# The dense pass of an expert layer: one-hot rows in two bytes, weights in three two-byte parts

## The diff under test

The pieces hold 8 tokens in place of 4, so there are 32 in each half, and there are 2 buffers of one-hot rows in place of 3. The one-hot rows are two-byte values with the token as the innermost index. The weight is split into three two-byte parts (`d_sp`) whose sum stands for it; VectorE multiplies `oh_b` by all three parts (`oh_w`), and ScalarE's `ow` is gone. TensorE makes three products for each token, summed in PSUM. Pieces go to PSUM banks 4 and 0 in turn. Each piece is copied out by one `we` of the same 512 columns as before, where one copy took two pieces. The counter is repeated 8 times in a two-byte tile, and the small tiles move to the space of constants that are no longer used. The weights by which the list is spread are adapted.

```diff
-    NTOK = 4
+    NTOK = 8
     NPIECE = 2 * P // NTOK
-    NEV = NPIECE // 2
-    OHR, VRR = 3, 3
+    OHR, VRR = 2, 3
+    WBANK = (4, 0)
...
-        if stage in ("oh", "dy", "d_ab"):
-            return 0, {"oh": 2.2, "dy": 1.3, "d_ab": 0.9}[stage]
+            return {"dm": 3.2, "wm": 2.4, "d_T": 0.7}[stage], 0
+        if stage in ("oh", "dy", "d_ab", "d_sp"):
+            return 0, {"oh": 5.8, "dy": 1.3, "d_ab": 1.5, "d_sp": 0.9}[stage]
...
                 def wm(ps, half, p):
 
                     o = (2 * ps + half) * NPIECE + p
-                    pe.wait_ge(ow_d, o + 1)
-                    if p % 2 == 0:
-                        pe.wait_ge(we_d, NT_D + o // 2)
+                    pe.wait_ge(oh_d, NT_D + o + 1)
+                    if o >= 2:
+                        pe.wait_ge(we_d, NT_D + o - 1)
+                    if half and p == 0:
+                        pe.wait_ge(dy_d, 2)
                     for a in range(NTOK):
-                        c = (p % 2 * NTOK + a) * NB
-                        ins = pe.matmul(pb[:, 4, c:c + NB], oh_a[o % OHR][:, a, :], oh_b[o % OHR][:, a, :],
-                                        start=True, stop=True)
+                        for x in range(3):
+                            ins = pe.matmul(pb[:, WBANK[o % 2], a * NB:(a + 1) * NB], oh_a[o % OHR][:, :, a],
+                                            oh_w[o % OHR][:, x, :, a], start=(x == 0), stop=(x == 2))
                     ins.then_inc(wm_d, 1)
...
-                def ow(ps, half, p):
-
-                    o = (2 * ps + half) * NPIECE + p
-                    j, t0 = divmod(p * NTOK, P)
-                    act.wait_ge(oh_d, NT_D + o + 1)
-                    for a in range(NTOK):
-                        b = oh_b[o % OHR][:, a, :]
-                        ins = act.activation(b, b, ACT.Copy, scale=dT[:, j, 2, t0 + a:t0 + a + 1])
-                    ins.then_inc(ow_d, 1)
...
+                def d_sp(ps, j):
+
+                    dve.wait_ge(we_d, 2 * ps + j + 1)
+                    step(dve.tensor_tensor(w_rest, pb[:, WBANK[j], 2 * P:3 * P], dT[:, j, 2, :], ALU.subtract))
+                    step(dve.tensor_copy(dT[:, j, 3, :], w_rest))
+                    step(dve.tensor_tensor(dT[:, j, 4, :], w_rest, dT[:, j, 3, :], ALU.subtract))
...
-                    shape = [P, NTOK, NK]
-                    dve.tensor_tensor(oh_a[o % OHR], iota[:].unsqueeze(1).to_broadcast(shape),
-                                      dT[:, j, 0, t0:t0 + NTOK].unsqueeze(2).to_broadcast(shape), ALU.is_equal)
-                    shape = [P, NTOK, NB]
-                    dve.tensor_tensor(oh_b[o % OHR], iota[:, half * NB:(half + 1) * NB].unsqueeze(1).to_broadcast(shape),
-                                      dT[:, j, 1, t0:t0 + NTOK].unsqueeze(2).to_broadcast(shape), ALU.is_equal
-                                      ).then_inc(oh_d, 1)
+                    shape = [P, NB, NTOK]
+                    steps[0] += 1
+                    dve.tensor_tensor(oh_b[o % OHR], iota8[:, half * NB:(half + 1) * NB, :],
+                                      dT[:, j, 1, tok].unsqueeze(1).to_broadcast(shape), ALU.is_equal).then_inc(dve_s, 1)
+                    shape = [P, NK, NTOK]
+                    dve.tensor_tensor(oh_a[o % OHR], iota8, dT[:, j, 0, tok].unsqueeze(1).to_broadcast(shape), ALU.is_equal)
+                    dve.wait_ge(dve_s, steps[0])
+                    shape = [P, 3, NB, NTOK]
+                    dve.tensor_tensor(oh_w[o % OHR], oh_b[o % OHR].unsqueeze(1).to_broadcast(shape),
+                                      dT[:, j, 2:5, tok].unsqueeze(2).to_broadcast(shape), ALU.mult).then_inc(oh_d, 1)
```

More of the change, by code:

```diff
@@ L180, in build @@
     NB = NK // 2
-    NTOK = 4
+    NTOK = 8
     NPIECE = 2 * P // NTOK
-    NEV = NPIECE // 2
-    OHR, VRR = 3, 3
+    OHR, VRR = 2, 3
+    WBANK = (4, 0)
+    assert NPIECE % 2 == 0 and NTOK * NB == 512
     NT_D = 2 * len(PASSES)
@@ L478, in dense @@
             put(j + 2, "d_cp", ps, j)
-        at = 3
+            put(j + 3, "d_sp", ps, j)
+        at = 4
         for half in range(2):
@@ L482, in dense @@
                 put(at + p, "oh", ps, half, p)
-                put(at + p, "ow", ps, half, p)
                 put(at + p + 1, "wm", ps, half, p)
-                if p % 2:
-                    put(at + p + 1, "we", ps, half, p // 2)
+                put(at + p + 1, "we", ps, half, p)
             at += NPIECE + 2
@@ L500, in cost @@
         if stage in ("dm", "wm", "d_T"):
-            return {"dm": 3.2, "wm": 1.2, "d_T": 0.7}[stage], 0
-        if stage in ("oh", "dy", "d_ab"):
-            return 0, {"oh": 2.2, "dy": 1.3, "d_ab": 0.9}[stage]
+            return {"dm": 3.2, "wm": 2.4, "d_T": 0.7}[stage], 0
+        if stage in ("oh", "dy", "d_ab", "d_sp"):
+            return 0, {"oh": 5.8, "dy": 1.3, "d_ab": 1.5, "d_sp": 0.9}[stage]
         g = args[0] if args else LASTG
@@ L831, in build @@
         DO0 = DV0 + VRR * D
-        OHN = NTOK * (NK + NB)
-        oh_a = [R[:, DO0 + k * OHN:DO0 + k * OHN + NTOK * NK].rearrange("p (t a) -> p t a", t=NTOK) for k in range(OHR)]
-        oh_b = [R[:, DO0 + k * OHN + NTOK * NK:DO0 + (k + 1) * OHN].rearrange("p (t b) -> p t b", t=NTOK)
+        OHN = NTOK * (NK + 3 * NB) // 2
+        oh_a = [R[:, DO0 + k * OHN:DO0 + k * OHN + NTOK * NK // 2].bitcast(BF16).rearrange("p (a t) -> p a t", t=NTOK)
                 for k in range(OHR)]
-        DT0 = DO0 + OHR * OHN
-        dT = R[:, DT0:DT0 + 6 * P].rearrange("p (j x t) -> p j x t", j=2, x=3)
-        assert DT0 + 6 * P <= 22592
+        oh_w = [R[:, DO0 + k * OHN + NTOK * NK // 2:DO0 + (k + 1) * OHN].bitcast(BF16).rearrange(
+            "p (x b t) -> p x b t", x=3, t=NTOK) for k in range(OHR)]
+        OB0 = DO0 + OHR * OHN
+        oh_b = [R[:, OB0 + k * NB * NTOK // 2:OB0 + (k + 1) * NB * NTOK // 2].bitcast(BF16).rearrange(
+            "p (b t) -> p b t", t=NTOK) for k in range(OHR)]
+        assert OB0 + OHR * NB * NTOK // 2 <= 22592
+        gf16 = gf[:].bitcast(BF16)
+        dT = gf16[:, 0:10 * P].rearrange("p (j x t) -> p j x t", j=2, x=5)
+        w_rest = gf[:, 5 * P:6 * P]
+        iota8 = mixw[:].rearrange("p g c -> p (g c)").bitcast(BF16)[:, 0:NK * NTOK].rearrange("p (a t) -> p a t", t=NTOK)
         ab_f = [R[:, DO0 + j * OHN:DO0 + j * OHN + 2 * P].rearrange("p (x k) -> p x k", x=2) for j in range(2)]
@@ L913, in build @@
         y_out = [sem("y_out0"), sem("y_out1")]
-        oh_d, ow_d, wm_d, we_d, dm_d, dy_d = (sem(x) for x in ("oh_d", "ow_d", "wm_d", "we_d", "dm_d", "dy_d"))
+        oh_d, wm_d, we_d, dm_d, dy_d = (sem(x) for x in ("oh_d", "wm_d", "we_d", "dm_d", "dy_d"))
         HN_COPIED = [PH * GN + 1, PH * GN + 2]
@@ L1666, in d_turn @@
                     pe.wait_ge(w_d, ENDS[t] // GRP)
-                    if k:
-                        pe.wait_ge(we_d, k)
                     for x in range(3):
                         src = ab_f[j][:, x, :] if x < 2 else gw[:, t % NI, :]
-                        ins = pe.transpose(pb[:, 4, x * P:(x + 1) * P], src, ident[:])
+                        ins = pe.transpose(pb[:, WBANK[j], x * P:(x + 1) * P], src, ident[:])
                     ins.then_inc(wm_d, 1)
@@ L1693, in dm @@
                             pe.wait_ge(dy_d, 2)
-                        pe.wait_ge(we_d, NT_D + NEV * (2 * ps + half + 1))
+                        pe.wait_ge(we_d, NT_D + NPIECE * (2 * ps + half + 1))
                     pe.wait_ge(wu_in[u % VRR], vr_in(u))
@@ L1974, in d_cp @@
                     act.wait_ge(wm_d, k + 1)
-                    act.activation(dT[:, j].rearrange("p x t -> p (x t)"), pb[:, 4, 0:3 * P], ACT.Copy).then_inc(we_d, 1)
-                def ow(ps, half, p):
-                    o = (2 * ps + half) * NPIECE + p
-                    j, t0 = divmod(p * NTOK, P)
-                    act.wait_ge(oh_d, NT_D + o + 1)
-                    for a in range(NTOK):
-                        b = oh_b[o % OHR][:, a, :]
-                        ins = act.activation(b, b, ACT.Copy, scale=dT[:, j, 2, t0 + a:t0 + a + 1])
-                    ins.then_inc(ow_d, 1)
+                    act.activation(dT[:, j, 0:3].rearrange("p x t -> p (x t)"), pb[:, WBANK[j], 0:3 * P], ACT.Copy
+                                   ).then_inc(we_d, 1)
                 def we(ps, half, e):
-                    o = (2 * ps + half) * NEV + e
-                    act.wait_ge(wm_d, NT_D + 2 * o + 2)
+                    o = (2 * ps + half) * NPIECE + e
+                    act.wait_ge(wm_d, NT_D + o + 1)
                     if o == 0:
@@ L1994, in we @@
                         act.wait_ge(dm_d, NB * (2 * ps + half))
-                    j, t0 = e // (NEV // 2), e % (NEV // 2) * 2 * NTOK
-                    act.activation(dw[j][:, :, t0:t0 + 2 * NTOK], pb[:, 4, :].rearrange("p (t b) -> p b t", b=NB),
+                    j, t0 = divmod(e * NTOK, P)
+                    act.activation(dw[j][:, :, t0:t0 + NTOK], pb[:, WBANK[o % 2], :].rearrange("p (t b) -> p b t", b=NB),
```

(17 more changed lines are left out.)

## What the kernel has to compute

```python
u = peer_u[idx]
a = jax.nn.gelu(jnp.einsum('cd,chkd->chk', xc, u).astype(jnp.float32), approximate=False)
v = peer_v[idx]
return jnp.einsum('chk,chkd->cd', (g * a).astype(v.dtype), v).astype(xc.dtype)
```

## Baseline

| | |
|---|---|
| Median of 3 runs | 3594.57 us |
| Profiled execution | 3613.5 us, span 3611.7 us |
| TensorE busy | 2777.2 us (77%) |
| VectorE busy | 2637.8 us (73%) |
| GpSimd busy | 2275.2 us (63%) |
| ScalarE busy | 1209.3 us (33%) |
| Read from HBM | 1230.09 MB, 349 GB/s over the span |

### One profiled run, no edit

One profiled execution on the slowest core, in us unless ns is written; L12 is line 12 of the kernel. 1 busy time (PEld: TensorE's weight loads), 2 busy tenths in 40 slices (PEclk: granted clock), 3 DMA queues, 4 the chain that ended last, 5 costly groups with the idle time before them and its releaser, 6 DMA issues. The chain is left out here.

```text
span 3611.7 us, 35714 instructions
## 1 busy us (share of the span) xinstructions
PE 2777.2 (77%) x10994; PEld 1761.8 (49%) x10994; DVE 2637.8 (73%) x6158; ACT 1209.3 (33%) x2077; POOL 2275.2 (63%) x1942
## 2 busy tenths in 40 slices
PE   7896598799985987777997964246798786768885
PEld 4665445576554544433443443246654346654433
DVE  2218778797678988777898898877766778675565
ACT  2112342431233543243321243237641126751111
POOL 0006644677556667867877667766677676677774
PEclk9898696778997987887998985568899998879997
DMA  6359997999999999989999999899999999999998
GB/s 153 102 168 367 347 301 232 334 375 382 366 377 364 358 374 373 353 298 362 364 382 396 408 373 371 325 371 351 344 386 409 409 409 392 353 365 409 409 409 352
DMA packets 426308, 1261.81 MB, mean 349 GB/s; under 512 B 61063, under 2 KB 106791, under 8 KB 426106
## 3 DMA queue, kind: packets, MB, share of 16 engines
q0 software_dynamic: 276480, 1006.76, 73.1%
q1 hardware_dynamic: 141701, 247.01, 20.0%
q10 hardware_dynamic: 7936, 5.77, 0.5%
HBM read 1230.09 MB, written 29.29 MB: 349 GB/s over the span
## 5 line engine op out<-in xcount | busy, mean ns | idle before, releaser
L981 POOL DMA_INDIRECT ubuf<-in_peer_u_dram,idx x1088 | 1289.6, 1185 | 888.4 <-issue 304.3
L2432 DVE CUSTOM_DVE_ANT_0 ubuf<-ubuf,hnf 128x1024 f32<-128x1024 f32 x946 | 1141.5, 1222 | 257.4 <-DMA ubuf<-in_peer_u_dram,idx 204.6
L993 POOL DMA_INDIRECT vbuf<-in_peer_v_dram,idx x832 | 982.4, 1181 | 430.8 <-issue 216.1
L1744 PE MATMUL pY<-ident,vbuf 128*128 128x128 f32 x3904 | 635.0, 318 | 469.4 <-ACT vbuf L2029 363.3
L1744 PEld LDWEIGHTS pY<-ident,vbuf 128*128 128x128 f32 x3904 | 537.8, 166 | 618.1 <-ACT vbuf L2029 416.8
L2029 ACT ACTIVATE vbuf<-vbuf,gw 128x1024 f32<-128x1024 f32 x488 | 549.0, 1141 | 565.2 <-DMA vbuf<-in_peer_v_dram,idx 503.3
L2453 DVE SCALAR_TENSOR_TENSOR acc<-vbuf,gw,acc 128x1024 f32<-128x1024 f32 x344 | 442.1, 1285 | 78.4 <-DMA vbuf<-in_peer_v_dram,idx 67.1
L1698 PE MATMUL pb<-R 128*128 128x512 f32 x1024 | 478.0, 617 | 3.2 <-issue 3.2
L1593 PE MATMUL pb<-R 128*128 128x256 f32 (+2 forms) x1152 | 364.1, 477 | 8.7 <-DMA R<-in_w_in_dram 4.9
L1698 PEld LDWEIGHTS pb<-R 128*128 128x128 f32 x1024 | 197.2, 200 | 219.8 <-issue 218.6
L1593 PEld LDWEIGHTS pb<-R 128*128 128x128 f32 x1152 | 222.0, 194 | 140.3 <-issue 91.7
(11 more groups left out here) (265 smaller groups left out, 2777.2 us busy)
## 6 DMA issues: line engine op xcount, KB each, us to landing
R<-in_peer_v_dram SPq DMA_DIRECT2D x128, 512.0 KB
R<-in_w_in_dram SPq DMA_DIRECT2D x12, 2048.0 KB
R<-in_w_in_dram SPq DMA_DIRECT2D x24, 1024.0 KB
R<-in_w_query_dram SPq DMA_DIRECT2D x24, 1024.0 KB
ubuf<-in_peer_u_dram,idx POOLq DMA_INDIRECT x1088
vbuf<-in_peer_v_dram,idx POOLq DMA_INDIRECT x832
R<-in_w_out_dram SPq DMA_DIRECT2D x12, 1024.0 KB
R<-in_x_prompt_dram SPq DMA_DIRECT2D x16, 512.0 KB, 9.8
```

The lines of the kernel that those rows point to most:

```text
L981: pool.indirect_dma_start(out=ubuf[:, n % RING, :], out_offset=None, in_=peer_u[0], in_offset=bass.IndirectOffsetOnAxis(ap=idx[:, t % NI, ...
L993: pool.indirect_dma_start(out=vbuf[:, v % RING, :], out_offset=None, in_=peer_v[0], in_offset=bass.IndirectOffsetOnAxis(ap=idx[:, t % NI, ...
L1744: ins = pe.matmul(pYt[:, c, :], vbuf[:, v % RING, c * P:(c + 1) * P], ident[:], start=(first and c % 4 == 0), stop=(last and c % 4 == 3), ...
L2432: dve.tensor_tensor_reduce(ubuf[:, n % RING, :], ubuf[:, n % RING, :], hn, 1.0, 0.0, ALU.mult, ALU.add, dots[:, q % 2, n % GRP:n % GRP + 1 ...
```

## On the chip

Change in run time: +1.3%.

The changed kernel takes 3638.77 us (median of 9 runs, 3631.52 to 3656.33) against 3595.12 us (10 runs) of the kernel before on the same chip: ratio 1.0128, 95% interval 1.0106 to 1.0149. It is slower by about 46 us by that ratio (44 by the two medians), where about 30 us of gain were forecast.

The account below looks back on a forecast made before the run. No engine was full in the two stretches; the ring of handovers held them, row transfers next. VectorE and TensorE unchanged, half of 61 us, some 30 us, comes off: 3,565 us, range 3,530 to 3,615.

Parts of the forecast that it names:

- ScalarE's share and one handover fewer in the ring, plus two banks: In the two piece stretches: the whole gain, with ScalarE's scaling (about 135 us in both) removed; not expected to come off whole.
- the ring: In the two piece stretches, pieces pass from VectorE to ScalarE to TensorE and back, with no engine full.
- half of 61 us: Both stretches would be 61 us shorter at 408 GB/s; half was taken, some 30 us.
- coarser pieces: With VectorE 77 to 80% busy, a reason to take only half of the 61 us in the two stretches.
- The gain that was counted: Some 30 us in the two piece stretches, from ScalarE's removed scaling, one handover fewer and two banks.
- the row transfers are the next limit: In the two stretches, row transfers at 352 and 359 GB/s cap the gain; 408 GB/s would make them 61 us shorter.
- VectorE's term: Building four tokens' weights: about 1.03 us before, about 1.07 us after at 0.70 ns per two-byte element; no change.
- The slower case: Spread-out weight loads cost some 0.2 us per pass, 300 us against 168, filling TensorE: about 3,635 us; slower had chance 0.20.

## Looking back

### Why the prediction was wrong

**Main cause, shown.** The pieces doubled to 8 tokens, and the whole product block of a piece, 24 passes (matmuls) of TensorE or about 3 us, stands in the slot of its copy-out `we`, that is, in the same step of the fixed list; before, the 4 tokens of one piece stood there, about 1.3 us. ScalarE runs its queue in order: it waits at the copy-out before it scales the next gathered rows, so TensorE transposes these rows later, their buffers come free later, and GpSimd issues the next gathers later. In the two stretches of pieces ScalarE's idle time before the copy-outs rose from 131 to 309 us, GpSimd's wait for a buffer from 76 to 124 us, and in the first stretch the same bytes came at 327 in place of 352 GB/s. With the copy-out put one slot later and nothing else changed (the passes, the two buffers and the weights of the list as in the changed kernel), the ratio to the kernel before fell from 1.0128 to 1.0023. In the kernel before, two 4-token blocks joined in the copy-out's slot, with four-byte passes and the scaling as they were, cost 1.22% by themselves; a part of that can be VectorE's, whose buffers this returns later.

**The step that failed.** The prediction took "ScalarE's share and one handover fewer in the ring, plus two banks" as pure gain and expected half of 61 us. It put nothing for the wait of the copy-out on a block twice as large, and named coarser pieces only as a reason to take half. It counted busy time by engine and never looked at what stands behind the block in ScalarE's queue. The second bank couldn't help either: the copy-out waited for the block of its own slot, so the two banks weren't used to let one piece be multiplied while the other was copied. One slot later they were. The second bank even brought a wait of its own: it holds the dense products of the first half, and the first block of the second half waits until VectorE has taken them out, once, with TensorE idle for 10.7 us. The kernel with the copy-out one slot later has this wait too, at ratio 1.0023, so it isn't the main cause; what it costs wasn't separated.

**The gain that was counted is small.** With ScalarE's 512 scalings left out and nothing else changed, the kernel before took 3572.72 in place of 3578.15 us, ratio 0.9976: 5 to 9 us, not 30. ScalarE was busy 172 of 258 us in the first stretch, yet this work held up little. That the row transfers are the next limit, as the prediction had it, fits the traces but wasn't tested: with the copy-out one slot later the DMA engines stood at 0.98 and 0.96, at 365 and 356 GB/s. The 408 GB/s of the dense stretch, from which the 61 us were worked out, were reached with streamed rows among the gathers and not in any stretch of pieces run here at 8 tokens (327 to 368).

**VectorE's term was right.** Expected were 0.70 ns for each two-byte element, about 2.1 us a piece; it took 424 + 689 + 950 = 2,063 ns. That two-byte operands run a two-input operation at twice the rate of four-byte ones is also what the Trainium skill's page "VectorE: DVE Perf Modes", section "The perf-mode tier table", states; the trace agrees, with 689 ns for 1,024 two-byte elements and for 512 four-byte ones.

**TensorE was mis-sized, but that isn't the cause.** Expected was 0.32 us a token; it was 198.1/512 = 0.39. The values 16 bytes apart cost it: with the same counts and values side by side the passes took 77.4 us in all. But that kernel was still 0.7% slower than the one before, while with the slow passes kept and only the copy-out moved the ratio was 1.0023.

**The slower case had nearly the right time for the wrong reason.** The prediction's own slower case gave 3,635 us, from weight loads of 0.2 us for each pass that fill TensorE with 300 us. The passes took 198 us, TensorE was busy 228 of 278 us in the first stretch, and the same passes with the copy-out later cost almost nothing. That the measured 3,638.77 us lies so near it is luck.

**The clock goes along with the order.** In the two stretches it fell from 0.81 and 0.83 to 0.63 and 0.62 with the change, rose to 0.76 and 0.72 when the copy-out alone moved one slot later, and fell to 0.72 and 0.57 in the kernel before with two pieces' blocks joined. It doesn't set the time alone: with values read side by side it was 0.75 and 0.76 and the kernel 0.7% slower; with the products of the first weight part alone it was 0.73 and 0.70 and the kernel level with the one before. How much of the 46 us the longer transposes add to the wait wasn't separated: no run held the clock while it changed the order.

**Two short blocks that weren't alike.** Side-by-side reads gave back less than half of what the first weight part alone did, although the passes' busy time is about the same, 77.4 and 73.1 us. Read from ScalarE's side the two differ: its copy-out began a median of 3.57 us after the first pass of the block with side-by-side reads, 1.48 us with the first part alone, and 4.05 us in the changed kernel. That is the order of the three losses (0.72%, 0.03%, 1.28%). Why the copy-out with side-by-side reads began a median of 2.3 us behind the recorded end of its block stays open.

### What to carry to other kernels

Before work is taken off an engine, look at what stands in its queue behind each of its waits: an engine that runs in order passes a wait on to all that follows, here to the buffers of the gathers. A larger piece makes that wait longer even when the engine's busy time falls, and two banks help only if the copy-out is placed a slot behind the product. Count the time that an engine stands at such a wait, and not its busy time alone, before calling it free. Price a removed piece of work by leaving it out in a run, not by its busy time.

### What the runs showed of the hardware

- Two-byte matmuls of 128x128 weights and 64 columns, with both operands read 16 bytes apart, started a median of 122 ns after one another in the trace, at the granted clock of 2.4 GHz and at 1.2 GHz alike. With side-by-side values in the same buffers they started 29 ns after one another at 2.4 GHz and 53 ns at 1.2 GHz. Which operand costs it wasn't tried.
- The Trainium skill's page "TensorE: Matmul & The Clock Gate", section "Wait — 56ns, not 53.3ns?", gives the time from start to start as columns over the clock, with about 2.5 ns more at 2.4 GHz; an estimate from it for 64 columns is 29 and 53 ns. The side-by-side passes agree with it, the spread-out ones don't.
- The Trainium skill's page "SBUF — State Buffer", section "Door 1", says that reads that go to a new 16-byte line each time pay a penalty. The spread-out passes took 93 ns more at 2.4 GHz (122 against 29); that the lines are the reason was not tried.
- The copy-out was released later than the recorded end of the block that it waited for: in one turn of the pieces of the changed kernel the block ends at 2403.30 + 3.12 = 2406.42 us, and the copy-out, which waited for it, starts at 2407.81. Over its copy-outs that waited the median was 0.96 us, and 2.3 us with side-by-side reads. The ends of matmuls are modelled in the profile, so this wait is read from ScalarE's side.
